# A pooling mixer's input projection computed by tokens, with 512 weight columns moving, its result transposed in 32 by 32 squares and placed; the first pieces of x and of the weights cut smaller

### Which function is being tuned?

```python
POOL_WINDOWS = (2, 4, 8, 16)
def pool_mixer(x, w_in, w_group, scale, w_out):        # x: 1 x 256 x 2048
    u = (x @ w_in).reshape(B, S, N_POOL_GROUPS, POOL_GROUP_DIM)   # 4 groups of 512
    uf = u.astype(jnp.float32)
    cs = jnp.cumsum(uf, axis=1)
    t = jnp.arange(S)
    outs = []
    for g, w in enumerate(POOL_WINDOWS):
        c = cs[:, :, g]
        lagged = jnp.pad(c, ((0, 0), (w, 0), (0, 0)))[:, :S]
        cnt = jnp.minimum(t + 1, w).astype(jnp.float32)[:, None]
        outs.append((c - lagged) / cnt - uf[:, :, g])
    p = jnp.stack(outs, axis=2).astype(x.dtype)
    y = jnp.einsum('bsgc,gcd->bsgd', p, w_group).reshape(B, S, D) * scale
    return y @ w_out
...
    x = layer_norm(DEEPNORM_ALPHA * x + h, ln_mix_g[i], ln_mix_b[i])
    x = layer_norm(DEEPNORM_ALPHA * x + sqrelu_mlp(x, mlp_w_up[i], mlp_w_down[i]), ln_mlp_g[i], ln_mlp_b[i])
```

### Which lines change?

In the input projection, x becomes the stationary operand (128 tokens) and 512 weight columns move; a block is two PSUM banks of 128 tokens by 512 channels. VectorE transposes each bank in squares of 32 by 32 to `pool_turns`, and ScalarE moves the squares to their place in `u_pad` by 16 copies of 32 partitions (`place_u`), in place of one or two copies from PSUM. The first block takes x in five pieces and the weights in ten, the first of 256 KB each. The second quad is loaded and split by whole slots like the later ones, 12 warming matmuls are issued instead of 20, and the load of `compact` comes later, since `pool_turns` takes its place. The weights are packed in another order.

```diff
-WARM = 20
+WARM = 12
...
+X_PARTS = ((0, 2), (2, 4), (4, 8), (8, 12), (12, 16))
+W_PARTS = ((0, 0, 1), (0, 1, 2), (0, 2, 3), (0, 3, 4), (1, 0, 2), (1, 2, 4), (2, 0, 2), (2, 2, 4), (3, 0, 2), (3, 2, 4))
+ENDS = [n for n, (_, _, j1) in enumerate(W_PARTS) if j1 == 4]
+INNER = {n: i for i, n in enumerate(n for n in range(len(W_PARTS)) if n not in ENDS)}
+WITH_X = {0: 0, 2: 1, 4: 2, 6: 3, 8: 4}
...
+        pool_turns = at("pool_turns", 88, [P, 2, 512])
...
-            def quarter(q, p, s0, s1):
-
-                return raw[:, s0:s1, 512 * p:512 * p + 512], weights[q * SLOTS + p, :, 512 * s0:512 * s1].rearrange("p (a c) -> p a c", c=512)
-
-            def load_piece(p, s0, s1, landed_):
-                sp.dma_start(*quarter(0, p, s0, s1)).then_inc(landed_, 16)
-            for p in range(4):
-                sp.dma_start(x_in[:, 4 * p:4 * p + 4, :], x_t[p].rearrange("p (n t) -> p n t", t=T)).then_inc(x_landed[p], 16)
-                if p == 0:
-                    load_piece(0, 0, 2, piece_landed[0])
-                    load_piece(0, 2, 4, piece_landed[1])
-                elif p < 3:
-                    load_piece(p, 0, 4, piece_landed[p + 1])
-                else:
-                    for s in range(SLOTS):
-                        load_piece(3, s, s + 1, landed[s])
+            def load_x(n):
+                k0, k1 = X_PARTS[n]
+                a, b = (k % 4 * T for k in (k0, k1 - 1))
+                sp.dma_start(x_in[:, k0:k1, :], x_t[k0 // 4, :, a:b + T].rearrange("p (n t) -> p n t", t=T)).then_inc(x_landed[n], 16)
+
+            def load_part(n):
+                s, j0, j1 = W_PARTS[n]
+                c = slice(512 * j0, 512 * j1)
+                sp.dma_start(raw[:, s, c], weights[s, :, c]).then_inc(landed[s] if n in ENDS else piece_landed[INNER[n]], 16)
+            for n in range(len(W_PARTS)):
+                if n in WITH_X:
+                    load_x(WITH_X[n])
+                load_part(n)
...
-            for p in range(3):
-                sp.wait_ge(piece_lo, 4 * p + 4)
-                sp.dma_start(*quarter(1, p, 0, SLOTS)).then_inc(next_landed[p], 16)
-            for s in range(SLOTS):
-                sp.wait_ge(lo_ready, SLOTS + s + 1)
-                sp.dma_start(*quarter(1, 3, s, s + 1)).then_inc(landed[s], 16)
+            load_quads(1, 2)
...
-            def x_high(p):
-                act.wait_ge(x_landed[p], 16)
-                act.activation(xhi[:, 4 * p:4 * p + 4, :], x_in[:, 4 * p:4 * p + 4, :], ACT.Copy).then_inc(x_hi_ready, 1)
-            x_high(0)
-            for s in range(SLOTS):
-                act.wait_ge(piece_landed[s // 2], 16)
-                act.activation(whi[:, s, 0:512], raw[:, s, 0:512], ACT.Copy).then_inc(piece_hi, 1)
-            for p in range(1, 4):
-                x_high(p)
-                c = slice(512 * p, 512 * p + 512)
-                if p < 3:
-                    act.wait_ge(piece_landed[p + 1], 16)
-                for s in range(SLOTS):
-                    if p == 3:
-                        act.wait_ge(landed[s], 16)
-                    act.activation(whi[:, s, c], raw[:, s, c], ACT.Copy).then_inc(piece_hi if p < 3 else hi_ready, 1)
-            for p in range(2):
-                c = slice(512 * p, 512 * p + 512)
-                act.wait_ge(next_landed[p], 16)
-                act.wait_ge(quarter_used, p + 1)
-                act.activation(whi[:, :, c], raw[:, :, c], ACT.Copy).then_inc(piece_hi, 1)
...
-            load_compact(0)
+            def x_high(n):
+                k0, k1 = X_PARTS[n]
+                act.wait_ge(x_landed[n], 16)
+                act.activation(xhi[:, k0:k1, :], x_in[:, k0:k1, :], ACT.Copy).then_inc(x_hi_ready, 1)
+
+            def part_high(n):
+                s, j0, j1 = W_PARTS[n]
+                c = slice(512 * j0, 512 * j1)
+                act.wait_ge(landed[s] if n in ENDS else piece_landed[INNER[n]], 16)
+                act.activation(whi[:, s, c], raw[:, s, c], ACT.Copy).then_inc(hi_ready if n in ENDS else piece_hi, 1)
+            for n in range(len(W_PARTS)):
+                if n in WITH_X:
+                    x_high(WITH_X[n])
+                part_high(n)
+            hi4(1)
 
             def scale_resid(tt):
                 act.wait_ge(resid_landed, 16)
...
-            def copy_u(b):
-                wait_used(act, b)
-                if b == 0:
-                    for i in (0, 2):
-                        ins = act.activation(u_pad[:, 0, i:i + 2, PAD:PAD + T], ps[:, 2 * i:2 * i + 2, 0:T], ACT.Copy)
-                    ins.then_inc(block_free, 1)
-                else:
-                    act.activation(u_pad[:, b, :, PAD:PAD + T], block_ps(b % 2), ACT.Copy).then_inc(block_free, 1)
+            def place_u(b):
+
+                act.wait_ge(pool_turned, 2 * b + 2)
+                u = u_pad[:, b, :, PAD:PAD + T]
+                for i in range(4):
+                    for j in range(4):
+                        part = pool_turns[32 * i:32 * i + 32].rearrange("p t (k q c) -> p q t k c", q=4, c=32)[:, j]
+                        to = u[32 * j:32 * j + 32].rearrange("p k (t i c) -> p i t k c", t=2, c=32)[:, i]
+                        ins = act.activation(to, part, ACT.Copy)
+                ins.then_inc(block_free, 1)
 
             def pooled_high(g):
 
...
                 act.wait_ge(block_free, 2 + BLOCK["pool_group"] + g + 1)
                 act.activation(xhi[:, 4 * grp:4 * grp + 4, :], u_pad[:, g, :, PAD:PAD + T], ACT.Copy).then_inc(y_hi, 1)
                 hi1(QUAD["pool_out"], g)
-            copy_u(0)
+            place_u(0)
             hi1(2, 0)
             hi1(2, 1)
             pooled_high(0)
             hi1(2, 2)
             hi1(2, 3)
-            copy_u(1)
+            place_u(1)
             for tt in range(2):
                 scale_resid(tt)
             hi1(3, 0)
...
             pooled_high(1)
             hi1(3, 2)
             hi1(3, 3)
-            copy_u(2)
+            place_u(2)
             g0 = QUAD["pool_group"]
             hi1(g0, 0)
             hi1(g0, 1)
             pooled_high(2)
             hi1(g0, 2)
-            copy_u(3)
+            place_u(3)
             hi1(g0, 3)
+            act.wait_ge(block_free, 6)
+            load_compact(0)
             pooled_high(3)
             mixed_high(0)
             mixed_high(1)
...
-            def x_low_first(p):
-                a = slice(4 * p, 4 * p + 4)
-                dve.wait_ge(x_hi_ready, p + 1)
-                dve.tensor_tensor(xlo[:, a, :], x_in[:, a, :], xhi[:, a, :].bitcast(F32), ALU.subtract).then_inc(x_lo_ready, 1)
-            x_low_first(0)
-            for s in range(SLOTS):
-                dve.wait_ge(piece_hi, s + 1)
-                dve.tensor_tensor(wlo[:, s, 0:512], raw[:, s, 0:512], whi[:, s, 0:512].bitcast(F32), ALU.subtract).then_inc(piece_lo, 1)
+            def x_low_first(n):
+                k0, k1 = X_PARTS[n]
+                dve.wait_ge(x_hi_ready, n + 1)
+                dve.tensor_tensor(xlo[:, k0:k1, :], x_in[:, k0:k1, :], xhi[:, k0:k1, :].bitcast(F32), ALU.subtract).then_inc(x_lo_ready, 1)
+
+            def part_low(n):
+                s, j0, j1 = W_PARTS[n]
+                c = slice(512 * j0, 512 * j1)
+                if n in ENDS:
+                    dve.wait_ge(hi_ready, s + 1)
+                else:
+                    dve.wait_ge(piece_hi, INNER[n] + 1)
+                dve.tensor_tensor(wlo[:, s, c], raw[:, s, c], whi[:, s, c].bitcast(F32),
+                                  ALU.subtract).then_inc(lo_ready if n in ENDS else piece_lo, 1)
+
+            def turn_u(b):
+
+                if b:
+                    dve.wait_ge(block_free, 2 + b)
+                for tt in range(2):
+                    if tt == 0:
+                        dve.wait_ge(pool_made, b + 1)
+                    else:
+                        wait_used(dve, b)
+                    dve.transpose(pool_turns[:, tt, :], ps[:, 2 * (b % 2) + tt, :]).then_inc(pool_turned, 1)
+            for n in range(len(W_PARTS)):
+                if n in WITH_X:
+                    x_low_first(WITH_X[n])
+                part_low(n)
             lr, li, dt = lam[:, 0, :], lam[:, 1, :], par[:, 0, :]
-            for p in range(1, 4):
-                x_low_first(p)
-                c = slice(512 * p, 512 * p + 512)
-                for s in range(SLOTS):
-                    if p < 3:
-                        dve.wait_ge(piece_hi, 4 * p + s + 1)
-                    else:
-                        dve.wait_ge(hi_ready, s + 1)
-                    dve.tensor_tensor(wlo[:, s, c], raw[:, s, c], whi[:, s, c].bitcast(F32),
-                                      ALU.subtract).then_inc(piece_lo if p < 3 else lo_ready, 1)
...
+            for s in range(3):
+                lo1(1, s)
+            turn_u(0)
+            lo1(1, 3)
             lo1(2, 0)
             a_re, na_im, z_re, nz_im, z_im = c_pow[:, 0, 1, :], c_pow[:, 2, 1, :], *(z_pow[:, i, STEP - 1, :] for i in range(3))
```

(121 more changed lines are left out.)

### What does the profiler show before the change?

The page is one execution under the profiler, slowest core; times in us unless marked ns, Lnnn a source line. Parts: engine busy times, 40 slices in busy tenths (PEclk is TensorE's granted clock), DMA queues, the critical chain, the costliest instruction groups (busy, mean ns, idle before and its releaser), DMA issues.

```text
span 3137.0 us, 41348 instructions
## 1 busy us (share of the span) xinstructions
PE 3121.3 (100%) x15170; PEld 2638.1 (84%) x15170; DVE 2009.1 (64%) x1791; ACT 1911.3 (61%) x2593; POOL 440.5 (14%) x562
## 2 busy tenths in 40 slices
PE   9999999999999999999999999999999999999998
PEld 9988888888888888888888888879998888888887
DVE  6776665566565555567655655577876676666767
ACT  5457677666765556557555455556665865666655
POOL 2112443344352000000000000003330000000000
PEclk9999999999999999999999999999999999999999
DMA  8556665566556544546555555546445545545553
GB/s 314 188 191 223 210 210 205 204 217 210 197 176 228 192 163 172 189 161 255 187 188 199 192 196 188 188 146 229 165 183 180 211 183 205 196 175 204 185 203 120
DMA packets 116214, 613.99 MB, mean 196 GB/s; under 512 B 11040, under 2 KB 39840, under 8 KB 46624
## 3 DMA queue, kind: packets, MB, share of 16 engines
q1 hardware_dynamic: 93824, 598.64, 52.6%
q10 hardware_dynamic: 22304, 14.16, 1.5%
HBM read 600.17 MB, written 12.58 MB: 195 GB/s over the span
## 4 chain that ended last, share of the span: by engine, by line
PE 97%; DVE 2%; ACT 1%; DMA 1%; issue 0%; SPq 0%; ACTq 0%; DVEq 0%
PE ps L2493 28%; PE ps L2495 28%; PE ps L2494 28%; PE ps L2356 2%; PE ps L2358 2%; PE ps L2357 2%; PE ps L2393 1%; PE ps L2386 1%; PE ps L2380 1%; DMA raw<-weights 1%; PE ps L2566 0%; PE ps L2815 0%; PE ps L2518 0%; PE ps L2709 0%; PE ps L2690 0%; DVE wlo L1309 0%
## 5 line engine op out<-in xcount | busy, mean ns | idle before, releaser
L1309 DVE TENSOR_TENSOR wlo<-raw,whi 128x2048 fp32r<-128x2048 f32 x540 | 1233.8, 2295 | 804.5 <-ACT whi L614 801.3
L614 ACT ACTIVATE whi<-raw 128x2048 fp32r<-128x2048 f32 x540 | 1019.3, 1902 | 901.4 <-PE ps L2495 815.3
L2493 PE MATMUL ps<-whi,x_pair 128*128 128x512 f32 x2304 | 898.9, 390 | 0.0
L2495 PE MATMUL ps<-whi,x_pair 128*128 128x512 f32 x2304 | 896.5, 389 | 0.0
L2494 PE MATMUL ps<-wlo,x_pair 128*128 128x512 f32 x2304 | 896.4, 389 | 0.0
L2495 PEld LDWEIGHTS ps<-whi,x_pair 128*128 128x128 f32 x2304 | 432.4, 188 | 90.0
L2493 PEld LDWEIGHTS ps<-whi,x_pair 128*128 128x128 f32 x2304 | 432.5, 188 | 89.5
L2494 PEld LDWEIGHTS ps<-wlo,x_pair 128*128 128x128 f32 x2304 | 432.5, 188 | 89.4
L2493 PE MATMUL ps<-whi,hid_hi 128*128 128x512 f32 x1280 | 499.3, 390 | 0.0
L2494 PE MATMUL ps<-wlo,hid_hi 128*128 128x512 f32 x1280 | 498.0, 389 | 0.0
L2495 PE MATMUL ps<-whi,hid_lo 128*128 128x512 f32 x1280 | 498.0, 389 | 0.0
(11 more groups left out here) (394 smaller groups left out, 3253.2 us busy)
## 6 DMA issues: line engine op xcount, KB each, us to landing
raw<-weights SPq DMA_DIRECT2D x537, 1024.0 KB, 4.8
read_tab<-read_tables SPq DMA_DIRECT2D x2, 3072.0 KB, 10.5
raw<-weights SPq DMA_DIRECT2D x8, 640.0 KB, 9.2
read_tables<-c_wide ACTq DMA_DIRECT2D x32, 128.0 KB, 2.0
drive_tables<-drive_out ACTq DMA_DIRECT2D x16, 256.0 KB, 3.7
drive_tab<-drive_tables SPq DMA_DIRECT2D x4, 1024.0 KB, 9.2
x_in<-x_t SPq DMA_DIRECT2D x4, 512.0 KB, 8.8
raw<-weights SPq DMA_DIRECT2D x8, 256.0 KB, 9.9
```

The source lines that it names most:

```text
L614: act.activation(whi[:, s, 0:width], raw[:, s, 0:width], ACT.Copy).then_inc(hi_ready, 1)
L1309: dve.tensor_tensor(wlo[:, s, 0:width], raw[:, s, 0:width], whi[:, s, 0:width].bitcast(F32), ALU.subtract).then_inc(lo_ready, 1)
L2493: pe.matmul(o, xh[:, k, t], whi[:, s, c], start=first and j == 0, stop=False)
L2495: ins = pe.matmul(o, xl[:, k, t], whi[:, s, c], start=False, stop=last and j == 3)
```

### What were the times without the change?

| | |
|---|---|
| time, median of 3 runs | 3138.62 us (3137.91 to 3138.86) |
| span of the profiled execution | 3137.0 us, granted TensorE clock 0.999 |
| TensorE matmuls busy | 3121.3 us (100%) |
| TensorE's share of the chain that ended last | 97% |
| VectorE busy | 2009.1 us (64%) |
| ScalarE busy | 1911.3 us (61%) |
| VectorE, transpose of 128x512 from PSUM (elsewhere in the kernel), median | 717 ns |

### Faster or slower?

Slower: a run takes 0.56% more time than it did.

The change is slower. It takes 3155.98 us (median of 5 runs, 3155.74 to 3156.66) where the kernel before takes 3138.10: 17.9 us more, a ratio of 1.0056 with a 95% interval of 1.0045 to 1.0067. The profiled execution spans 3154.8 us against 3137.0.

A forecast was written before the change was run, and what follows sets the result against it. The prediction took TensorE's matmuls as the bound (97% of the chain). Output projection 14 to 18 us late, less 8 us gained, made 6 to 10 us net loss: 3146 us, range 3136 to 3153.

The forecast's parts named there:

- this ring: Pooling stage: place, window sums, mean, high part, weight split, low part, only then the next transposes; rounds longer than 21.8 us of matmuls.
- the output projection 14 to 18 us late: End of the pooling stage: groups 1 to 3 wait for late transposes, output copies and VectorE, delaying output projection 14 to 18 us.
- a gain of 8 us: Input projection on TensorE: cheaper matmuls, an earlier start and a vanished stop before block 1 together give back 8 us.
- the last transposes: Before pooling group 1: block 3's transposes end 10 to 14 us after block 3's matmuls should; group 1 waits for them.
- rounds of 27, 25 and 23 us: Pooling of successive blocks: estimated rounds with one doubling of 2 to 3 us less per block, against 21.8 us of matmuls.
- the condition on which the forecast gave the ring a chance to keep up with TensorE: GpSimd's sums run at 1.9 us each with less VectorE beside them; 3134 us, chance of faster 0.12.
- The tail: After the last transposes: group 2 waits for placing, last sum, mean and output copy, some 14 us more.
- 4.8 from matmuls: Input projection: 96 matmuls of 0.2275 us replace 192 of 0.12 per block; four blocks give back 4.8 us.
- 2.4 from an earlier start: Start of block 0: smaller first pieces should start TensorE about 2.4 us earlier.
- 1 from a stop ahead of block 1: TensorE between blocks 0 and 1: the 1 us stop before block 1 should go.
- the further VectorE turn: Pooling group 3: waits for one more VectorE turn after group 2's wait; no separate size given.

### Why the prediction had the direction right and the size wrong

**The main cause.** The change is 17.9 us slower because its program order makes the pooling of four blocks one serial chain, a ring that goes round once per block. A block's transposes stand in VectorE's program behind the low part of the block before it, and the 16 copies that place a block stand on ScalarE behind the splits that follow that block's high part. From one placing to the next the trace shows 28.5, 26.0 and 24.0 us (34.70, 63.21, 89.18 and 113.23 us), where a block's matmuls take 21.8. With the same instructions in another order, the transposes and placing ahead of the pooling split of the block before and the output copies of the first groups ahead as well, the kernel took 3135.2 us, against 3138.3 for the kernel before beside it (the 95% interval of the ratio is 0.9981 to 1.0000). With the order left and one copy of 1.06 us in place of the 16 copies of 6.82 us (the values then lie in wrong places) it took 3134.5 us. So either a shorter round or an open ring takes the loss away. It was not the load: in the stage ScalarE was 61% busy, VectorE 52% and GpSimd 33%.

**What failed in the forecast.** It had this ring, and a loss: the output projection 14 to 18 us late, less a gain of 8 us, so 6 to 10 us lost. Measured there are 21.9 us late and 4.9 us gained, so 17.0 us lost. The mechanism was right, and two terms were wrong in size: the last transposes were put 3 to 7 us too early, and the gain was put 3.1 us too high. A third, the fall of TensorE's clock, was put at nothing, and cost 1.2 us.

**The ring was undersized.** The forecast gave rounds of 27, 25 and 23 us, 75 in all; they took 78.5. In the first, two of the four doublings that make block 0's sums fell beside VectorE's splits of weights and took 3.87 and 3.84 us, one without a split beside it 1.90 us, so that the sums took 12.7 us; the 11.4 us of the kernel before, from which the forecast went, had only one such doubling, of 4.34 us. In the second round the doublings ran at 1.90 us each, the condition on which the forecast gave the ring a chance to keep up with TensorE, and the round was long all the same: block 1's mean waited 2 us behind weight splits that had become late themselves, behind ScalarE's scaling of the residual. In the third, one doubling took 3.97 us. The Trainium skill, page "SBUF — State Buffer", section "Who interferes with whom", says that a VectorE instruction with two inputs in SBUF, as the split's subtraction is, contends with a GpSimd instruction that reads SBUF; the trace agrees, with 3.87 against 1.90 us for one sum.

**The last transposes came later.** The forecast put their end 10 to 14 us behind the end of block 3's matmuls at full pace; it was 17.0 (113.19 against 30.68 plus three blocks of 21.84). Three rounds in place of three blocks make 13.0 us of that, where the forecast's own rounds make 9.5. The other 4.0 us are the start, for which the forecast's 10 to 14 left 0.5 to 4.5, so it is the rounds that carried the sum beyond. The first placing began 4.0 us after block 0, since the transposes stand on VectorE behind the split of a weight slot that landed only at 29.1 us.

**The tail was sized well.** From the last transposes to group 2 the forecast had some 14 us, through placing, the last sum, mean and output copy; the trace shows 113.19 to 127.47, 14.3 us. With the ring opened but the output copies left behind the last block's mean, 3140.3 us were measured, and with the copies ahead too 3135.2.

**The gain was oversized.** It was put at 8 us: 4.8 from matmuls, 2.4 from an earlier start, 1 from a stop ahead of block 1. The matmuls gave theirs: 96 at 0.2275 us make 21.8 us a block, against 23.0. The start gave almost nothing. TensorE began 1.6 us earlier, at 6.35 us, stood 1.34 and 0.61 us for later pieces, and began block 1 at 30.68 us, 1.3 us before the old kernel, where 4.6 were forecast. With the pieces as large as before and TensorE starting at 8.79 us, block 1 began at 30.66 us and the kernel took 3155.0 us. The forecast asked when the first piece lands and not when the later ones do.

**The clock was left out.** After the stop ahead of group 1 the granted clock was half, as these windows of the changed kernel show (length, PE busy, clock, DMA share, GB/s):

```profile
108.00:112.00 4.00, 0.00 (x0) 1.00 0.18 51
112.00:116.00 4.00, 2.71 (x13) 0.50 0.66 256
116.00:120.00 4.00, 4.00 (x25) 0.65 0.00 0
...
128.00:132.00 4.00, 4.00 (x21) 0.50 0.14 59
```

A matmul of 256 columns then took 0.21 us instead of 0.12, and block 3, group 1 and group 2 lasted 1.5, 2.5 and 2.3 us longer. The level is 1.2 GHz, down from 2.4. The Trainium skill, page "TensorE: Matmul & The Clock Gate", section "HAM oscillation — how this bites in real kernels", says that waits between stretches of matmuls drop the clock so that the next stretch starts slow; the trace agrees, with 0.50 granted behind a stop of 5.8 us. (With the ring opened alone the stretch started at full pace and slowed 0.8 us later, as the last section tells.) But most of these 6.3 us lay beside a chain that did not hang on them: group 2 waits for group 0's output copy on VectorE, which started at 125.72 us with group 1 at the lower clock and at 125.68 us in the run where 24, 36 and 50 extra matmuls held the clock up. With fewer extra matmuls, which end with the stops, the clock stayed full too, and the kernel took 3155.4 us, 0.6 less than the change. The output projection began 1.7 us earlier, and 0.6 of these come from an earlier block 0 in that execution, so the clock was worth 1.2 us. It was worth no more because group 3 then stood 0.8 us for the output copy of group 1. That is the further VectorE turn which the forecast had, and which the slow matmuls of group 2 hid.

**The sum.** Up to the output projection, stops of 15.5 us and 6.3 us of slow matmuls stand against 1.3 us of an earlier block 1 and 3.6 us of shorter blocks 1 to 3 (three times 1.2): 16.9 of the 17.0 us measured there. The other 0.8 us of the span lie behind this stage and are within the scatter: from the start of the output projection to the end, where the kernels do the same, the profiled executions took 3012.8 us before, 3013.5 us after and between 3012.5 and 3014.7 us in the other runs.

### What carries over to other kernels?

Where several engines in program order pass a tile on, follow one tile around and compare the length of a round with the time of the work that it feeds; busy shares say nothing of it. When a step grows on an engine with slack, look first at what its place in the order makes it wait for: here the same instructions in another order took 3135 us instead of 3156. Price a smaller first piece by the arrival of the last piece of the stage, and the cost of a fallen clock by whether the stretch that it slows is what the next step waits for.

### What did the hardware show that was not expected?

- The clock did not always fall within the stop. With the ring opened alone TensorE stood for 4.2 us, ran on for 0.8 us at the full pace of 0.12 us, and only then took 0.21 us a matmul for some 3 us. In the changed kernel the stop ahead of block 3 was shorter, 3.9 us, and the matmuls of 512 columns behind it were slow from the first on and for some 3 us, at 0.43 us each instead of 0.2275.
- A slow stretch can hide a wait. With the clock held up, group 2 took 2.3 us less than in the changed kernel, and TensorE stood 0.8 us for the output copy of group 1, a stop that the change does not show.
